# Hybrid GLA and stick-breaking block on eight cores: weight splits and loads moved in four places, another piece order for the last two products

### Which function is being tuned?

```python
h = rmsnorm(x, g_mix);  z = h @ w_in      # q_a k_a v_a lr_a gate_a q_b k_b v_b gate_b m_a m_b
log_a = log_sigmoid(lr_a @ w_alpha + b_alpha) / 16
o_a = rmsnorm(gla_mixer(q_a, k_a, v_a, log_a), g_gla_out)     # 4 heads, chunks of 64
y_a = (o_a * silu(gate_a)) @ w_out_gla
o_b = stick_breaking(q_b, k_b, v_b)                            # 8 heads, strictly causal
y_b = (o_b * silu(gate_b)) @ w_out_sb
x = x + (sigmoid(m_a) * y_a + sigmoid(m_b) * y_b) @ w_out
x = x + sigmoid(rmsnorm(x, g_ple) @ w_ple_gate) * (p @ w_ple)
return rmsnorm(x, g_final)
```

### What was edited?

It moves instructions and adds none. In five parts:

1. ACT makes the high parts of `ka` 2 and 3 before `gate_logs(1)`, and that of `qb` 0 behind `decays(1)`.
2. `qb` 3 and 4 get RAW slots of their own (used once), free once the keys of head 0 are done; four small tiles that lay there move to the end of the memory.
3. In the slice loop DVE makes the low part of `wva` k - 1 ahead of its wait for `w0` k.
4. `og` is streamed before `ple`.
5. `wo` and `pg` take four pieces on the first half of the rows of the factor (m of 0 and 1) before one that needs its second half. All four embedding products stand behind the transposes of u's first half, and DVE sums both halves of x before it takes the low part of `uT`.

```diff
-    SLICES_FIRST = [(0, 0), (1, 0), (0, 1), (2, 0), (3, 0), (1, 1), (2, 1), (3, 1)]
+    SLICES_FIRST = [(0, 0), (1, 0), (0, 1), (1, 1), (2, 0), (3, 0), (2, 1), (3, 1)]
...
     stream_halves("ob", w_out_sb)
+    stream_halves("og", w_out_gla)
     stream_rows("ple", w_ple, 0, range(PK))
-    for n_, w_ in (("og", w_out_gla), ("wo", w_out), ("pg", w_ple_gate)):
+    for n_, w_ in (("wo", w_out), ("pg", w_ple_gate)):
...
-    MORE_RAWS = [(piece_of["qb", 5], None), (piece_of["gb", 6], ("w", 2, 0)), (piece_of["mb", 2], ("ah", KD - 2)),
+    MORE_RAWS = [(piece_of["qb", 3], ("k", 0)), (piece_of["qb", 4], ("k", 0)), (piece_of["qb", 5], None), (piece_of["gb", 6], ("w", 2, 0)), (piece_of["mb", 2], ("ah", KD - 2)),
...
-            if name_of[n][0] != "ple":
+            if name_of[n] not in once:
...
-                if i == 3:
-                    is_taken(pe, "pT")
-                    embed((0, 0))
+                if i == KD // 2:
                     is_taken(pe, ("mT", 1))
-                if i == KD - 1:
-                    pe.wait_ge(xg_ready, 1)
-                    transpose_half("uT", 0, xg)
                 half_piece("wo", i, mT)
-            embed((0, 1), (1, 0))
+            pe.wait_ge(xg_ready, 1)
+            transpose_half("uT", 0, xg)
+            is_taken(pe, "pT")
+            embed((0, 0), (0, 1), (1, 0), (1, 1))
...
-                if i == 3:
-                    embed((1, 1))
+                if i == KD // 2:
                     is_taken(pe, ("uT", 1))
...
             decays(0)
+            high_parts("ka", 3)
             gate_logs(1)
-            high_parts("ka", 2)
             is_full(act, "qaT")
             frees(copy(qaT[:, :], at("qaT")[:, :]), "qaT")
+            decays(1)
             high_parts("qb", 0)
-            decays(1)
...
                     square(half(x1, 0), ROW_U, half(junk, 0))
+                    high_parts(*POST[34])
...
+                if k:
+                    low_pieces("wva", k - 1)
                 is_full(dve, ("w0", k))
...
-                if k:
-                    low_pieces("wva", k - 1)
...
+            low_pieces(*POST[31])
+            sum_half(0)
+            low_pieces(*POST[33])
+            sum_half(1)
+            low_turn(("uT", 0), uT[:, LO, 0:4, :], uT[:, HI, 0:4, :])
+            low_pieces(*POST[35])
+            low_turn(("uT", 1), uT[:, LO, 4:8, :], uT[:, HI, 4:8, :])
```

More of the change, by code:

```diff
@@ L181, in hybrid_block, with take_slots @@
                   (piece_of["ple", 1], ("ah", KD - 1))]
-    def take_slots(which, few, more):
+    def take_slots(which, few, more, once):
         slot, turn_, before_, last, count = {}, {}, {}, {}, {}
@@ L195, in hybrid_block @@
     first_gate = piece_of["gb", 0]
-    raw_slot, raw_turn, raw_before = take_slots(list(range(len(pieces))), RAWS, MORE_RAWS)
-    high_slot, _, high_before = take_slots(split_pieces, HIGHS, MORE_HIGHS)
+    raw_slot, raw_turn, raw_before = take_slots(list(range(len(pieces))), RAWS, MORE_RAWS,
+                                                (("qb", 3), ("qb", 4), ("ple", 0), ("ple", 1)))
+    high_slot, _, high_before = take_slots(split_pieces, HIGHS, MORE_HIGHS, (("ple", 0), ("ple", 1)))
     RAW_FREE, HIGH_FREE = dict(MORE_RAWS), dict(MORE_HIGHS)
@@ L215, in hybrid_block @@
     RAW_AT = [R4 + 4 * i for i in range(RAWS)] + [
-        R3 + 3.125, R1 + 16, R3 + 7.125, R3 + 11.125, R0 + 40, R0 + 44, R2 + 4]
+        R1 + 24, R1 + 52, R3 + 3.125, R1 + 16, R3 + 7.125, R3 + 11.125, R0 + 40, R0 + 44, R2 + 4]
     HIGH_AT = [R4 + 4 * (RAWS + i) for i in range(HIGHS)] + [
@@ L236, in hybrid_block @@
     SPANS = (NB - 1) * (NB - 1)
-    e0s, to_end, step_, span_ = [[place(f"{n}{i}", [P, w_], R1 + 28 * i + 24 + o_) for i in range(2)] for n, w_, o_ in (
-        ("e0s", NB, 0), ("to_end", CPB * NB, 0.125), ("step", SPANS, 0.25), ("span", SPANS, 0.5))]
+    e0s, to_end, step_, span_ = [[place(f"{n}{i}", [P, w_], R4 + 36 + 0.53125 * i + o_) for i in range(2)]
+                                 for n, w_, o_ in (("e0s", NB, 0), ("to_end", CPB * NB, 0.03125),
+                                                   ("step", SPANS, 0.09375), ("span", SPANS, 0.3125))]
     LR_A, LR_B, LR_C = 0, 2 * RANK, 4 * RANK
@@ L1717, in _, with sum_half @@
             dve.wait_ge(xo2_in, 16)
-            for c in range(2):
-                low_pieces(*POST[31 + 2 * c])
+            def sum_half(c):
                 is_full(dve, ("wo", c))
@@ L1723, in _ @@
                 v.tensor_tensor(half(xg, c), half(x1, c), half(gple, c), ALU.mult).then_inc(xg_ready, 1)
-                low_pieces(*POST[31 + 4 * c])
-                low_turn(("uT", c), uT[:, LO, 4 * c:4 * c + 4, :], uT[:, HI, 4 * c:4 * c + 4, :])
+            low_pieces(*POST[31])
[5 more added lines that the diff above has]
+            low_turn(("uT", 1), uT[:, LO, 4:8, :], uT[:, HI, 4:8, :])
             low_pieces(*POST[-1])
```

### Where does the old version spend its time?

How to read it: one execution, slowest core, us unless ns; L and a number is a source line. 1 busy time by engine, 2 the same in 40 slices (tenths; PEclk the granted TensorE clock), 3 DMA queues, 4 the chain that set the end, 5 groups by cost and what they waited for, 6 DMA issues and landing times.

```text
span 459.1 us, 6483 instructions; the slowest of 8 cores (444.6 to 459.1 us)
## 1 busy us (share of the span) xinstructions
PE 409.7 (89%) x2238; PEld 357.7 (78%) x2238; DVE 245.5 (53%) x259; ACT 229.0 (50%) x353; POOL 145.4 (32%) x64
## 2 busy tenths in 40 slices
PE   0799979999899999999999999998697999859783
PEld 0776858888778988998988898988686988647573
DVE  2575494836643530455556282421212287998895
ACT  2888636054264523568656243231123398915475
POOL 4675370210442221332101011010112268864560
PEclk9999895699999889999999999999898988979998
DMA  8983420110796890005217576442253869939801
GB/s 184 324 225 86 99 46 2 45 30 17 170 269 206 275 264 11 1 1 156 83 39 212 159 232 167 160 137 38 101 169 152 286 194 335 327 140 271 293 35 46
DMA packets 37779, 68.69 MB, mean 150 GB/s; under 512 B 4274, under 2 KB 17074, under 8 KB 37748
## 3 DMA queue, kind: packets, MB, share of 16 engines
q1 hardware_dynamic: 37460, 68.03, 49.9%
q10 hardware_dynamic: 288, 0.26, 0.3%
HBM read 67.76 MB, written 0.52 MB: 149 GB/s over the span
## 4 chain that ended last, share of the span: by engine, by line
PE 68%; DVE 8%; issue 8%; ACT 7%; DMA 7%; POOL 1%; SPq 1%; ACTq 0%; DVEq 0%; POOLq 0%
PE psT L951 9%; PE psC L686 8%; PE psT L962 7%; PE psA L921 6%; PE psB L811 5%; PE psB L921 4%; PE psA L811 4%; DVE LOW L592 3%; PE psA L983 3%; ACT HIGH L1072 3%; PE psC L883 3%; DMA xin<-in_x 3%; DMA hnf<-in_x 3%; PE psB L972 2%; PE psA L709 2%
## 5 line engine op out<-in xcount | busy, mean ns | idle before, releaser
L592 POOL TENSOR_TENSOR LOW<-RAW,HIGH 128x1024 fp32r<-128x1024 f32 x40 | 110.8, 2780 | 161.3 <-ACT HIGH L1072 161.2
L1072 ACT ACTIVATE HIGH<-RAW 128x1024 fp32r<-128x1024 f32 x82 | 83.0, 1054 | 22.7 <-DMA RAW<-in_w_in 12.2
L592 DVE TENSOR_TENSOR LOW<-RAW,HIGH 128x1024 fp32r<-128x1024 f32 x42 | 81.6, 1962 | 15.6 <-ACT HIGH L1072 15.5
L649 POOL TENSOR_TENSOR hnf<-hnf,small 128x1024 f32<-128x1024 f32 x8 | 15.2, 1898 | 127.4 <-DMA hnf<-in_x 127.4
L951 PE MATMUL psT<-WT,hnh 128*128 128x512 f32 (+1 forms) x192 | 50.0, 347 | 0.0
L951 PEld LDWEIGHTS psT<-WT,hnh 128*128 128x128 f32 x192 | 34.0, 188 | 4.5
L1441 DVE TENSOR_TENSOR ahl<-psT,ahh 128x512 fp32r<-128x512 f32 x8 | 5.5, 692 | 54.2 <-ACT ahh L1072 54.2
L951 PE MATMUL psT<-WT,hnl 128*128 128x512 f32 (+1 forms) x96 | 33.3, 347 | 0.0
L1628 DVE TENSOR_TENSOR_SCAN T<-T,T 128x1024 f32<-128x1024 f32 (+7 forms) x8 | 11.1, 1392 | 36.6 <-ACT T L1301 36.6
L686 PE MATMUL psC<-HIGH,hTo 128*128 128x512 f32 x96 | 30.3, 417 | 0.0
L921 PE MATMUL psA<-HT,QP 128*128 128x512 f32 (+1 forms) x144 | 29.7, 361 | 0.0
(11 more groups left out here) (237 smaller groups left out, 927.7 us busy)
## 6 DMA issues: line engine op xcount, KB each, us to landing
RAW<-in_w_in SPq DMA_DIRECT2D x64, 512.0 KB, 6.2
xin<-in_x SPq DMA_DIRECT2D x8, 512.0 KB, 11.8
RAW<-in_wk_t SPq DMA_DIRECT2D x8, 512.0 KB, 4.6
hnf<-in_x SPq DMA_DIRECT2D x8, 512.0 KB, 6.1
RAW<-in_w_out_sb SPq DMA_DIRECT2D x8, 512.0 KB, 5.6
RAW<-in_w_out_gla SPq DMA_DIRECT2D x8, 512.0 KB, 6.8
RAW<-in_w_out SPq DMA_DIRECT2D x8, 512.0 KB, 5.7
RAW<-in_w_ple_gate SPq DMA_DIRECT2D x8, 512.0 KB, 6.1
```

Source lines behind the costliest of these rows:

```text
L592: ins_of(LOW[raw_slot[n]][:, :], raw(n)[:, :], HIGH[high_slot[n]][:, :].bitcast(F32), ALU.subtract).then_inc(w_low[on_pool(n)], 1)
L649: g.tensor_tensor(hnf[k % 2][:, :, :], hnf[k % 2][:, :, :], rs, ALU.mult).then_inc(hn_scaled, 1)
L1072: return s.activation(out_, in_, ACT.Copy, scale=scale)
```

### What were the times without the change?

| | |
|---|---|
| median of 3 runs | 458.12 us |
| all runs | 456.99, 458.12, 486.68 us |
| the profiled execution | 460.76 us |
| span of its slowest core, core 0 | 459.1 us |
| spans of the other cores | 444.6 to 455.3 us |
| PE / DVE / ACT / POOL busy on core 0 | 409.7 / 245.5 / 229.0 / 145.4 us |
| moved by DMA | 68.7 MB, 150 GB/s |

### What was predicted before the run?

TensorE, busy 89% of the span, was taken as the bound, shortened only by removing waits and low clock. 11.4 + 2.4 + 11.8 + 2.2 = 27.8 us, less 2 for the 0.81 clock, gave 433 us, range 424 to 445.

### What happened to the run time?

Change in run time: -4.5%.

The changed kernel takes 438.06 us (median of 4 runs, 436.06 to 439.92) against 458.59 for the kernel before: a ratio of 0.9549, 95% interval 0.9495 to 0.9602, so 20.7 us or 4.5% faster. The forecast was 433, with a range of 424 to 445. Its profiled execution took 436.06 us.

A forecast was written before the change was run, and what follows sets the result against it.

The forecast's parts named there:

- rival (c): Slice loop: with faster passes late slices become the wait, half the loop's gain is lost, 438 us; chance 0.05.
- (b): Rival at the last products: the `ple` pair costs `wo` 1 two turns, 6 us, clock falls behind it, 439; chance 0.11.
- the tail: Last products, new order: 6.2 - 1.6 - 1.4 - 1.0 = 2.2 us gained, bounds +6 and -2.
- Heads: Before head 0's first scores: 2.9 us wait and 8.5 us of half clock go, 11.4 us gained; bounds 2.9 and 11.4.
- loop: Value products of the slice loop: 8.8 us of waits and 3.0 us more go, 11.8 us gained; bounds 5.2 and 11.8.
- `qb` slots: `qb` 3 and 4 loaded a whole head earlier: waits of 1.6 and 0.8 us around piece 4 go, 2.4 us gained.
- the 2 us set aside for the clock: Whole kernel: 2 us held against the gain because filled stretches may see more of the 0.81 clock.
- The new wait at `wo` 1: Last products: DVE makes two `ple` before `wo` 1, so PE waits a new 3.3 us there.
- The bare end of the chain: Last half row of `pg`: PE has one piece less to cover ACT's chain between the gates, 1.4 us lost.
- the first, 6.2 us: Last products: with `og` 1 made first, its 7.1 us wait becomes 3.2 and low clock of 2.3 goes, together 6.2.
- The danger that was named: Last sum: `xg` of the second half and POOL's low part of `pg` 2 collide; if POOL is first, 2.4 us more.
- Rival (e): Whole kernel slower than before: PE without waits makes the 0.81 clock last, 468 us; chance 0.03.

The follow-up runs named there:

- four rearrangements: Changed kernel without the `qb` slots, the `ple` pair behind `wo` 1, split around `wo` 3, behind `wo` 3, or `ple` 0 on POOL: 436.71, 440.65, 434.68, 437.65 us.
- less work: Changed kernel with zeros written in place of the low parts of the two `ple` pieces: 436.26 us, ratio 0.9498.

### Why was the prediction right where it was, and the steps that failed?

**The number.** 433 us were forecast and 438.06 measured, inside 424 to 445. The value lies nearer to rival (c)'s 438 and (b)'s 439, without making either true. No wait for a slice came, so (c) is out. Of (b) two cores show the two turns at `wo` 1 (5.1 and 5.9 us), and its "the tail gives nothing" is what the undone last products show in their stage; but its 439 does not follow from that, as 433 already held 3.3 us of that wait, and the forecast without the tail's 2.2 us is 435.2. Heads and loop both stood in the sum at their upper bounds, so these two could only miss downward. In the tail's sum, 0.5, 1.2, 2.0 and 1.1 make 4.8, not 4.9, which changes nothing.

**Heads: right.** 11.4 us forecast, 11.4 in the mean of the cores, 9.8 by the stage when undone, 12.2 by the mean span and 12.8 by the time. No wait before the first scores, clock 1.00 from 66 to 105, `qd` of head 0 at 0.29 us. VectorE's timeline, `qd` of heads 1 and 2, core 2:

```profile
76.85 2.48 DVE L1563 TENSOR_TENSOR qd<-qaT,qd 128x128 f32<-128x128 f32 x1
...
94.68 0.28 DVE L1563 TENSOR_TENSOR qd<-qaT,qd 128x128 f32<-128x128 f32 x1
```

The collision moved to head 1, which "gets that rhythm" of head 2 in the prediction; it did not, but PE had slack there and did not wait.

**`qb` slots: the step that failed.** "POOL then starts piece 4 right behind piece 3, two microseconds and more before 123.60" came true, and the wait at piece 4 went. But the step asked only whether piece 4 would be ready. It did not ask what POOL's earlier start runs into: VectorE's products of head 3, and the low part of `qb` 5 queued behind them. Instead of gaining 2.4 us the step cost 1.6 by the stage and 2.9 by undoing: an error of 4 to 5 us, the largest in the sum. The loop's 2.5 us come next, and the 2 us set aside for the clock hid part of both. The prediction used exactly this rule for head 0, from the earlier trace rows, and not here.

**Loop: right in the mechanism, on core 0.** All waits went and none for a slice came (rival c). The size, 11.8, was read on core 0, which had 8.8 us of waits and 0.5 in the clock behind two. The other cores had less to lose, 111.7 to 119.3 us before against 121.2, and the undone loop shows 5.2 us on core 1. Mean gain 9.3, by undoing 10.1 in the time, 8.1 in the mean span, 7.9 in the stage: the forecast took core 0's waits, and its two passes with half clock, for those of every core. "The others lose the same waits" was the wrong sentence: what the slowest core gains is no measure of what the slowest of eight gains, as another one is then the slowest.

**Last products: small as forecast, but by luck.** Forecast 2.2. The 1.8 of the stage table are not this part's: undone, the same stage takes 83.6 us, no more than the changed kernel's 84.0 and 83.2. By undoing the time loses 1.0, within the scatter, and without the slots nothing. The new wait at `wo` 1 was forecast as 3.3 us behind two `ple`, and is 3.1 to 5.9; the wait of 1.5 for the first sum is there on three cores (1.3 to 1.7), that of 0.6 at `pg` 6 on six (0.6). Half clock behind `wo` 1 stood at 1.0 us in the sum; it lasts 3.4 or 6.8 us on seven cores, which is at most 1.7 or 3.4 us lost. The bare end of the chain was 1.4 in the sum and is 0.9: PE's end to the end of the span went from 7.3 to 8.2. The term that failed is the first, 6.2 us: it was counted on the kernel before, and of the 7.1 us at `og` 1 the other parts of the change take half, with or without the new order. ScalarE's two gates, core 0, as in the earlier trace rows:

```profile
420.75 0.69 ACT L1406 ACTIVATE gp<-psB,small 128x512 f32<-128x512 f32 x1 [1.97 <-PE psB L712]
...
424.44 0.47 ACT L1406 ACTIVATE gp<-psB,small 128x256 f32<-128x256 f32 x1
```

They are 3.7 us apart, 3.9 before. The danger that was named, `xg` of the second half meeting POOL's low part of `pg` 2, came true on core 2, the slowest: that `xg` took 2.83 us, and PE waited 1.5 for the turn of u behind it.

**The 0.81 clock: the 2 us set aside were not needed for the reason given.** There was less of it, not more: 48 us a core in the mean before, 6 in the changed kernel. Core 0 had it once in the changed kernel, over 24 us (window of core 0):

```profile
404.50:428.00 23.50, 18.93 (x99) 16.22 (x97) 15.73 (x19) 15.21 (x28) 10.02 (x4) 0.81 0.27 79
```

Rival (e) is out. The Trainium skill (TensorE: Matmul & The Clock Gate, The HAM clock gate) says that 13/16 comes within about 5 to 20 us of a third core of a die starting dense matmuls and stays as long as the load does. The trace disagrees here: from 66 to 105 PE is busy for 39.00 of 39.00 us on all eight cores, at 1.00 on each.

**Sum.** 11.4 - 1.6 + 9.3 + 1.8 = 20.9 us of the mean core, and 0.1 in the other stages. The forecast's 25.8 less 4.0 for the slots, 2.5 for the loop and 0.4 for the last products, plus the 2 set aside, is the same 20.9. By undoing, the same terms are 12.8, -2.9, 10.1 and 1.0, so that the table closes does not prove each of its rows.

### What carries over to other kernels?

An earlier load or a filled idle time of GpSimd is not free: look up what VectorE does in that time, and what stands behind it in VectorE's queue, before a wait of TensorE is counted as removed. If VectorE is nearly full in a stretch and GpSimd much in use (34 and 26 us of 40 here, in the mean of the cores), re-ordering their operations can just move a wait of TensorE: four rearrangements here did, and less work shortened it. Count a gain on the kernel as it will be with the other parts in: the wait at `og` 1 was half gone before the new order came to it. Read a gain on all cores, not on the slowest, since the next slowest may have had half of its waits.

### What did the runs show of the hardware?

**The same wait, quite different half clock.** In the kernel with the old last products PE waited 3.1 us at `qb` 5 on every core. Two of its cores, the first product behind the wait and the window 114 to 140. Core 5:

```profile
118.89 0.47 PE L711 MATMUL psB<-HIGH,hTo 128*128 128x512 f32 x1 [3.12 <-DVE LOW L594]
```

```profile
114.00:140.00 26.00, 22.56 (x147) 19.89 (x146) 13.53 (x17) 12.18 (x28) 7.75 (x4) 1.00 0.59 165
```

Core 6:

```profile
115.33 0.77 PE L711 MATMUL psB<-HIGH,hTo 128*128 128x512 f32 x1 [3.13 <-DVE LOW L594]
```

```profile
114.00:140.00 26.00, 24.66 (x88) 21.46 (x89) 8.39 (x8) 4.65 (x8) 5.45 (x2) 0.54 0.30 92
```

One stays at 1.00, the other has 0.5 for 23.9 us. Over the six profiles with this wait, 36 of 48 cores had half clock behind it, for 3.4 to 23.9 us, 6.7 in the mean over all 48. With half of that time lost, an estimate, it costs up to 3.3 us on a core and 12 on an unlucky one. As the time is that of the slowest of eight, the unlucky core can set it. A wait of 3 us should thus cost more in the time than in the mean of the cores. The prices fit, within their intervals: the slots cost 2.2 and 2.7 us in the mean span, 2.9 and 5.8 by the ratios. What picks the length is open.

**0.81 without a cause in the kernel.** It stood on all eight cores of the kernel before, for 15 to 78 us in total, and on two of the changed one. In the twelve later profiles no core shows it, the changed kernel's second one among them. So the kernel's density alone does not decide it; what does was not tried.
